# First stage of an eight-core hybrid attention and retention layer: whole-group loads, a reordered product list and bf16 bias tables

**Profiler page.** The page is one execution under the profiler, slowest core; times in us unless marked ns, Lnnn a source line. Parts: engine busy times, 40 slices in busy tenths (PEclk is TensorE's granted clock), DMA queues, the critical chain, the costliest instruction groups (busy, mean ns, idle before and its releaser), DMA issues.

```text
span 1269.0 us, 22355 instructions; the slowest of 8 cores (1257.6 to 1269.0 us)
## 1 busy us (share of the span) xinstructions
PE 1063.0 (84%) x6890; PEld 542.5 (43%) x7006; DVE 529.3 (42%) x1169; ACT 390.0 (31%) x615; POOL 571.6 (45%) x713
## 2 busy tenths in 40 slices
PE   2697899999469998887434699989998999989995
PEld 0454555444235555554312344434444444445342
DVE  0241434434557888888513004630364026700122
ACT  0121222322025777776412232223221321123000
POOL 6273655121004666667314573137422762246332
PEclk9898999999579999998567799999999999989998
DMA  9899975874235667664978694139522962047001
GB/s 149 136 136 159 157 121 104 196 155 140 61 107 137 144 162 181 162 159 110 206 178 208 116 153 87 59 85 155 93 83 75 151 124 84 34 85 132 1 34 51
DMA packets 94146, 154.42 MB, mean 122 GB/s; under 512 B 12012, under 2 KB 54248, under 8 KB 93008
## 3 DMA queue, kind: packets, MB, share of 16 engines
q0 software_dynamic: 31952, 74.24, 36.6%
q1 hardware_dynamic: 59768, 70.34, 19.9%
q10 hardware_dynamic: 2312, 8.41, 1.6%
HBM read 191.48 MB, written 35.68 MB: 179 GB/s over the span
## 4 chain that ended last, share of the span: by engine, by line
PE 68%; DMA 9%; POOL 6%; DVE 6%; issue 5%; ACT 2%; POOLq 1%; SPq 1%; DVEq 0%; ACTq 0%
PE pp L1694 18%; PE pp L1719 17%; PE pp L579 12%; PE pp L555 6%; PE pp L1667 4%; DMA arenaX<-w_in 2%; PE pp L1278 2%; DMA arenaZ<-ln2b 2%; DMA arenaY<-c_cs 2%; PE pp L1708 1%; POOL arenaX L844 1%; ACT arenaX L1355 1%; DVE arenaY L746 1%; DMA vp<-arenaY 1%; POOL arenaY L830 1%
## 5 line engine op out<-in xcount | busy, mean ns | idle before, releaser
L579 PE MATMUL pp<-arenaX,arenaY 128*128 128x512 bf16 (+2 forms) x1021 | 235.8, 373 | 19.1 <-DMA arenaX<-w_in 9.1
L1694 PE MATMUL pp<-arenaY 128*128 128x512 bf16 x998 | 231.7, 387 | 11.8 <-ACT arenaY L1774 9.6
L1719 PE MATMUL pp<-arenaX,arenaY 128*128 128x512 bf16 x1002 | 221.5, 379 | 1.3 <-issue 0.2
L1954 POOL TENSOR_TENSOR arenaY<-arenaY 128x512 bf16<-128x512 f32 x128 | 132.6, 1036 | 129.4 <-ACT arenaY L1791 128.8
L1694 PEld LDWEIGHTS pp<-arenaY 128*128 128x128 bf16 x1024 | 99.1, 99 | 128.6 <-issue 20.0
L579 PEld LDWEIGHTS pp<-arenaX,arenaY 128*128 128x128 bf16 x1080 | 98.5, 99 | 126.4 <-issue 35.2
L1719 PEld LDWEIGHTS pp<-arenaX,arenaY 128*128 128x128 bf16 x1024 | 99.6, 98 | 118.4 <-issue 0.4
L1355 ACT ACTIVATE arenaX<-pp,negm 128x1024 bf16<-128x1024 f32 x96 | 106.9, 1114 | 96.0 <-PE pp L1278 85.6
L1791 ACT ACTIVATE arenaY<-pp 128x512 f32<-128x512 f32 x128 | 76.4, 597 | 163.4 <-PE pp L1694 123.3
L830 POOL TENSOR_TENSOR arenaY<-arenaY 128x256 bf16<-128x256 f32 (+4 forms) x76 | 47.2, 622 | 152.6 <-DVE arenaY L746 152.0
L555 PE MATMUL pp<-arenaY,arenaX 128*128 128x512 bf16 x384 | 89.8, 392 | 27.3 <-DMA arenaY<-xt 23.9
(11 more groups left out here) (206 smaller groups left out, 1430.9 us busy)
## 6 DMA issues: line engine op xcount, KB each, us to landing
arenaY<-w_up POOLq DMA_DIRECT2D x64, 512.0 KB, 5.7
arenaY<-xt POOLq DMA_DIRECT2D x49, 256.0 KB, 7.1
arenaX<-VV SPq DMA_DIRECT2D x69, 130.0 KB, 3.7
arenaX<-w_down POOLq DMA_DIRECT2D x8, 1024.0 KB, 10.2
arenaX<-w_in POOLq DMA_DIRECT2D x28, 256.0 KB, 15.1
arenaX<-xt POOLq DMA_DIRECT2D x26, 256.0 KB, 7.6
arenaZ<-xo SPq DMA_DIRECT2D x10, 512.0 KB, 4.3
y_p<-arenaZ ACTq DMA_DIRECT2D x10, 512.0 KB, 2.6
```

What stands on the lines that cost most here:

```text
L579: ins = e.matmul(out[:, c0:512], lhsT=x_t[:, c, :], rhs=wj[j][:, c, c0:512], start=c == 0, stop=c == 7)
L1694: ins = e.matmul(ps[use % 4], lhsT=wup[rk % 4][:, k % 2, c, :], rhs=x1T[:, c, :], start=c == 0, stop=c == 7)
L1719: ins = e.matmul(ps[use % 4], lhsT=hT[:, c, t * 128:(t + 1) * 128], rhs=wdn[:, c, half * 512:(half + 1) * 512], start=c == 0, stop=c == 31)
L1954: e.tensor_tensor(out=hT[:, k, :], in0=relu_t[hk % 2], in1=relu_t[hk % 2], op=ALU.mult).then_inc(s_hT, 1)
```

**Starting point.**

| | us |
|---|---|
| median of 3 runs | 1280.02 (1277.82 to 1295.94) |
| profiled execution, span | 1269.0 (cores 1257.6 to 1269.0) |
| TensorE (PE) busy in the span | 1063.0, 84% |
| first stage, 0 to 325 us of the span: PE busy | 265.46 |
| first stage: idle before matmuls that wait for the DMA of x | 23.9 + 2.9 |
| first stage: the same for the DMA of w_in | 9.1 |

**Task.**

```python
def in_projection(x, w_in):
    u = jnp.einsum('btd,de->bte', x, w_in)          # 1024 -> 3584 = 7 blocks of 512
    q_a, k_a, v_a, q_r, k_r, v_r, g_r = jnp.split(u, offs, axis=-1)
...
def dilated_branch_prompt(q, k, v, window, dil, rel_bias):
    bias = rel_bias[t5_bucket(jnp.clip(rel, 0, sub_win) * dil)]
    logits = jnp.einsum('nbqhd,nbkhd->nbhqk', qb, kb) * HD_ATT ** -0.5 + bias
    ...
def retention_chunk(q, k, v, state):
    ...
    k_dec = k * jnp.exp(lg * (C - 1.0 - n))
    new_state = jnp.exp(lg * C) * state + jnp.einsum('bkhd,bkhv->bhdv', k_dec, v)
def reference(...):
    o_att = mix_dilations([dilated_branch_prompt(q_a, k_a, v_a, w, d, rel_bias)
                           for w, d in ((128, 1), (512, 4), (2048, 16))])
    o_ret, st_p = retention_prompt(rotary(q_r, pos_p), rotary(k_r, pos_p) * DK_RET ** -0.5, v_r)
    y_ret = retention_output(o_ret, g_r)
    x1 = layernorm(ALPHA * x + concat(o_att, y_ret) @ w_out)
    y = layernorm(ALPHA * x1 + relu(x1 @ w_up)**2 @ w_down)
```

**Change tried.** Host-side, x is laid out by groups of four tiles and by pairs of far tiles, w_in by blocks of 512 columns, and the rotary table by groups of four tiles in the order of use. A group of x, a pair of far tiles, a block of w_in and a group of the rotary table are each one DMA. The list `first` is built anew: attention's k and v of groups 0 and 1 come ahead of any retention work, then retention of near tiles 0 to 3, a far pair, near 4 to 7, a far pair; from group 2 on, far pairs stand between the dense products, up to group 6. The flips move from the halo tiles to the first 24 dense products of the own groups. The scratch tensor of the bias, its four read-back buffers and the mirror matrix are bf16.

```diff
-    tiles = near[0:4] + far[0:2]
-    for k in range(12):
-        tiles += near[4 + k:5 + k] + far[2 + 2 * k:4 + 2 * k]
+    tiles, first, kept = [], [], []
+
+    def dense(what, g):
+        if what == "v":
+            return [("unit", ("v", 4 * g + t)) for t in range(4)]
+        return [("unit", (what, g, c)) for c in range(4)] + [("squares", (what, g))]
+
+    def retained(some):
+        out = []
+        for t in some:
+            p = len(tiles)
+            tiles.append(t)
+            out.append(("unit", ("kr", p)))
+            if p >= 2:
+                out += [("kv", p - 2), ("state", p - 2)]
+            out.append(("unit", ("vr", p)))
+        return out
+
+    def pair():
+        i = len(kept)
+        kept.append(i)
+        return retained(far[2 * i:2 * i + 2]) + [("load_far", i + 2)]
+
+    first += dense("kT", 0) + dense("v", 0) + [("norm", ("kT", 0))] + dense("kT", 1) + [("table", 0), ("table", 1)]
+    first += dense("v", 1) + [("table", 2), ("table", 3), ("mask", 0), ("norm", ("kT", 1))]
+    first += retained(near[0:4]) + [("load_x", 2)] + pair() + retained(near[4:8]) + [("load_x", 3)] + pair()
+    for g in (2, 3):
+        first += dense("kT", g) + pair() + dense("v", g) + [("norm", ("kT", g))]
+        first += retained(near[4 * g:4 * g + 4]) + [("load_x", g + 2)] + pair()
+    for g in range(4, 8):
+        first += dense("kT", g)[0:4]
+        if g > 4:
+            first.append(("norm", ("qT", g - 1)))
+        first.append(("squares", ("kT", g)))
+        if len(kept) < 13:
+            first += pair()
+        first += dense("qT", g)[0:4] + [("norm", ("kT", g)), ("squares", ("qT", g))]
+        if len(kept) < 13:
+            first += pair()
+        first += dense("v", g)
+        if g < 7:
+            first.append(("load_x", g + 2))
+        if len(kept) < 13:
+            first += pair()
+        if len(kept) == 13 and ("kv", NHALO - 1) not in first:
+            first += [("kv", NHALO - 2), ("state", NHALO - 2), ("kv", NHALO - 1), ("state", NHALO - 1)]
+    assert len(kept) == 13 and len(tiles) == NHALO
...
+    flips, n = [], 0
+    for k, (what, x) in enumerate(first):
+        flips.append((what, x))
+        if what == "unit" and x == ("kT", 4, 0):
+            n = 1
+        elif n and n <= 24 and what == "unit" and x[0] in ("kT", "qT", "v"):
+            flips.append(("flip", n - 1))
+            n += 1
+    first = flips
...
-    xfar = [far_space[:, 1024 * i:1024 * (i + 1)].rearrange("p (c t) -> p c t", c=8) for i in range(4)]
+    xfar = [far_space[:, 2048 * i:2048 * (i + 1)].rearrange("p (s c t) -> p s c t", s=2, c=8) for i in range(2)]
...
-    FSC = dscr("FSC", [8, 1152], F32)
+    FSC = dscr("FSC", [8, 1152], BF16)
-    jflip = sb("jflipf", 128, F32)
+    jflip = sb("jflipb", 128, BF16)
...
-    hank = [samp_space[:, 256 * i:256 * (i + 1)] for i in range(4)]
+    Fb_sb = samp_space[:, 512:1088].bitcast(BF16)
+    hank = [samp_space[:, 128 * i:128 * (i + 1)].bitcast(BF16) for i in range(4)]
...
-    first = []
-    flips = list(range(24))
-    for p in range(NHALO):
-        todo = [("unit", u) for u in halo_units[p]]
-        if p >= 2:
-            todo[1:1] = [("kv", p - 2), ("state", p - 2)]
-        if p in near_at:
-            g, q = divmod(near_at.index(p), 4)
-            if q == 0:
-                todo.append(("squares", ("kT", g)))
-            if q == 1:
-                todo.append(("norm", ("kT", g)))
-            if q < 2 and g >= 1:
-                todo.insert(0, ("load_x", [4 * g + 4 + 2 * q, 4 * g + 5 + 2 * q]))
-        else:
-            todo.insert(0, ("far", far_at.index(p)))
-        if 4 <= p < 8:
-            todo.append(("table", p - 4))
-        if p == 8:
-            todo.append(("mask", 0))
-        if p >= 14 and flips:
-            todo.append(("flip", flips.pop(0)))
-        first.extend(todo)
-    for g in range(4, 8):
-        us = [("unit", u) for u in group_units[g - 4]]
-        todo = [("load_x", list(range(4 * g + 4, 4 * g + 8)) if g < 7 else [32])] + us[0:4]
-        if g == 4:
-            todo[2:2] = [("kv", NHALO - 2), ("state", NHALO - 2)]
-            todo[5:5] = [("kv", NHALO - 1), ("state", NHALO - 1)]
-        else:
-            todo.append(("norm", ("qT", g - 1)))
-        todo += us[4:8] + [("squares", ("kT", g)), ("taps", g - 4)] + us[8:10]
-        todo += [("norm", ("kT", g)), ("squares", ("qT", g))] + us[10:12]
-        first.extend(todo)
-    first += [("unit", u) for u in samp_units[0:3]] + [("norm", ("qT", 7))] + [("unit", u) for u in samp_units[3:]]
...
-        for p in range(4 * k, min(4 * k + 4, NT)):
-            kind, idx = tiles[p]
-            row = {"halo": idx, "own": NHALO + idx, "samp": NHALO + 16}[kind]
-            e.dma_start(out=cs_g[k % 2][:, p % 4, :], in_=c_cs[row * 128:(row + 1) * 128, :]).then_inc(s_cs[k % 2], 16)
+        e.dma_start(out=cs_g[k % 2].rearrange("p s d -> p (s d)"), in_=c_cs[k]).then_inc(s_cs[k % 2], 16)
...
-        w_in_v = w_in.rearrange("(c p) n -> p c n", p=128)
-
-        def load_cols(j, q):
-            e.dma_start(out=wj[j][:, 2 * q:2 * q + 2, :],
-                        in_=w_in_v[:, 2 * q:2 * q + 2, j * 512:(j + 1) * 512]).then_inc(s_winj[j], 16)
-
-        def load_x(k):
-
-            row = NFAR + k
-            if k >= 8:
-                e.wait_ge(s_pj, place[group_done(k // 4 - 2)] + 1)
-            e.dma_start(out=xg[k // 4 % 2][:, k % 4, :, :].rearrange("p c t -> p (c t)"), in_=xt[row]).then_inc(s_xg[k // 4 % 2], 16)
-
-        def load_far(k):
-            if k >= 4:
-                e.wait_ge(s_pj, place["vr", far_at[k - 4]] + 1)
-            e.dma_start(out=xfar[k % 4].rearrange("p c t -> p (c t)"), in_=xt[tiles[far_at[k]][1]]).then_inc(s_xfar[k % 4], 16)
-
-        for q in range(4):
-            load_cols(1, q)
-            load_x(q)
-        e.dma_start(out=identb, in_=c_ident).then_inc(s_identb, 16)
-        e.dma_start(out=hsel, in_=c_hsel).then_inc(s_identb, 16)
-        for j in (2, 4, 5):
-            for q in range(4):
-                load_cols(j, q)
-        for k in range(4):
-            load_x(4 + k)
-            if k < 3:
-                load_far(k)
-        e.wait_ge(s_const, 96)
+        def load_cols(j):
+            e.dma_start(out=wj[j].rearrange("p c n -> p (c n)"), in_=w_in[j]).then_inc(s_winj[j], 16)
+
+        def load_x(g):
+
+            if g >= 2:
+                e.wait_ge(s_pj, place[group_done(g - 2)] + 1)
+            if g == 8:
+                e.dma_start(out=xg[0][:, 0, :, :].rearrange("p c t -> p (c t)"), in_=xst).then_inc(s_xg[0], 16)
+            else:
+                e.dma_start(out=xg[g % 2].rearrange("p s c t -> p (s c t)"), in_=xgrp[g]).then_inc(s_xg[g % 2], 16)
+
+        def load_far(i):
+            if i >= 2:
+                e.wait_ge(s_pj, place["vr", far_at[2 * i - 3]] + 1)
+            e.dma_start(out=xfar[i % 2].rearrange("p s c t -> p (s c t)"), in_=xpair[i]).then_inc(s_xfar[i % 2], 16)
+
+        def load_taps(ks):
+            for k in ks:
+                b, dil = k // 3, DILS[k % 3]
+                src = bass.AP(cache, (b * 2048 + 2048 - 128 * dil) * 1024, [[dil * 1024, 128], [1, 1024]])
+                e.dma_start(out=taps[k], in_=src).then_inc(s_taps, 16)
+
+        load_x(0)
+        load_cols(1)
+        load_cols(2)
+        for dst, src in ((identb, c_ident), (hsel, c_hsel), (jflip, c_jflip)):
+            e.dma_start(out=dst, in_=src).then_inc(s_identb, 16)
+        load_x(1)
+        load_cols(4)
+        load_cols(5)
+        load_far(0)
+        load_far(1)
+        load_cols(0)
+        e.wait_ge(s_const, 80)
         for what, x in first:
             if what == "unit":
                 pool_combine(e, x)
-            elif what == "far":
-                if x + 3 < NFAR:
-                    load_far(x + 3)
-                if x < 12:
-                    load_cols((0, 3, 6)[x // 4], x % 4)
-            elif what == "load_x":
-                for k in x:
-                    load_x(k)
-            elif what == "taps":
-                b = x
-                if b == 0:
-                    e.wait_ge(s_pj, place["vr", far_at[-1]] + 1)
+                if x == ("kT", 3, 3):
+                    load_cols(3)
+                elif x == ("kT", 4, 3):
+                    load_cols(6)
+                elif x == ("kT", 5, 3):
                     e.wait_ge(s_fsc, 16)
                     e.wait_ge(s_tmm, 4)
-                for i, dil in enumerate(DILS):
-                    src = bass.AP(cache, (b * 2048 + 2048 - 128 * dil) * 1024, [[dil * 1024, 128], [1, 1024]])
-                    e.dma_start(out=taps[3 * b + i], in_=src).then_inc(s_taps, 16)
+                    load_taps(range(4))
+                elif x == ("kT", 6, 3):
+                    load_taps(range(4, 8))
+                elif x == ("kT", 7, 3):
+                    load_taps(range(8, 12))
+            elif what == "load_far" and x < 13:
+                load_far(x)
+            elif what == "load_x":
+                load_x(x)
```

(78 more changed lines are left out.)

**Predicted.** The first stage was taken as bound by loads early, then by TensorE. About 34 us saved, less 5 us for rotation and 2 us for flips, gave 27 us less than before: 1253 us, between 1237 and 1268.

**Outcome.** The edit cost 1.5% of the run time.

The changed kernel takes 1300.85 us (1298.3 to 1302.4) against 1280.43 us before; the ratio is 1.0147, with a 95% interval of 1.0109 to 1.0186. It is slower, and lies above the forecast's range. In some executions the cores of one die run at a lower granted clock and take some per cent longer; all ratios leave these out, while the medians given for the experiments are of all executions.

The account below looks back on a forecast made before the run.

Parts of the forecast that it names:

- the 24 flips fall within groups 4 and 5, beside stores on the same queue: 2 us: First stage, own groups: the moved flips, sharing a queue with stores, were to add 2 us.
- The early waits for loads: Early first stage, taken as bound by loads: 9.1, about 10 and perhaps 3 us of waits were to go.
- The 9.1 us for later w_in blocks: First stage: TensorE's idle time for later w_in blocks, 9.1 us, was to go behind some 28 us of dense products.
- The start: Wait of 23.9 us until the first x and w_in arrive; fewer, larger transfers were to give back perhaps 3.
- the 10 forecast for that stretch: Around 95 to 150 us: far pairs spread up to group 6 were to remove about 10 us of idle and slow time.
- The flips' matmuls: First stage: 48 float32 passes costing 15.8 us become 24 bf16 passes at about 170 ns, taking 4; 12 us go.
- The rotation in long runs of retention tiles: First stage: rotation with one pair of buffers is slower than TensorE's products in long retention runs, adding some 5 us.
- The later stages: Everything after the first stage was to keep its time.
- The wait at the barrier: TensorE's idle time at the first stage's barrier, 8.5 us, was to stay.
- The forecast's way to the other side: First stage: retention runs and packed flips wait 25 to 30 us more for rotation and read-back; time 1280 to 1285 us.
- within 2%: Whole kernel: outcome class of a time within 2% of the kernel before, given a chance of 0.42.

**Why the prediction was wrong.**

The forecast was 1253 us, 27 less than before; the time is 1300.85 us.

**The main cause.** The new list packs work that needs small transfers in flight into short stretches, where their landing time is no longer hidden. With the list of before put back, and all new loads and bf16 tables kept, the kernel takes 1270.25 us (0.9937 of before, against 1.0147): the list costs 27 us. Two transfers share this.

The larger part is the bias tables' read-backs. All 24 mirror matmuls (flips) follow one another, one per dense product of some 1.8 us, with four read-back buffers, so that a read-back has about 7 us; one landed in 6.2 us in the middle case, but in up to 21.7. TensorE waits 22.8 us for them. Leaving the flips packed but with eight buffers takes 1275.99 us, 19 us less. Spreading the flips over every fourth product takes 1274.96 us, 23 us less, and leaves 2.2 us of this wait.

The smaller part is the stores of v, with two buffers for each kind. With four and three buffers the kernel takes 1288.52 us, 11 us less. TensorE waits 14.8 us in flips behind ScalarE's copy of the last table, and this is the stores' doing too: with more buffers for v it fell to 0.6 us, and the wait for read-backs stayed at 23.0. ScalarE, which works in list order, is held at the evictions of v, and with a single PSUM bank for flips TensorE stops at the next flip. More buffers for v and spread flips together take 1264.47 us.

**The step that failed: "the 24 flips fall within groups 4 and 5, beside stores on the same queue: 2 us".** The place was seen and the price was not: 37.6 us of waits at flips, of which the 22.8 for read-backs were worth 19 to 23 us of time. The step gives no working for its 2 us. Four buffers of 7 us in all did not even cover the middle landing of the kernel before, 8.4 us (for tables of twice the bytes), and its longest was 16.4. There the landings were hidden: from 98.4 to 198.2 us a flip stood every 4.3 us on average, so that four buffers gave some 17 us.

**A term that was missing: the stores of v.** The sum has nothing for them. In the kernel before, a near tile's v product was followed by its retention products and two far tiles, and stores of up to 19.0 us went mostly unseen. In the changed kernel four v products take 7 us, and the chain holds stores of 16.7 us from 35.6 and 12.9 us from 53.1 on, with the DMA engines' share at 1.03 from 35 to 52 us and 0.86 from 52 to 66. TensorE has 20.5 us of work behind it at 45 us, against 12.5 before, and at 95 us 60.9, against 59.3: most of the early gain is lost again by then. In the own groups the flips among the v products turned the stores' wait into TensorE's.

**The early waits for loads: right in kind, and lost again.** The 9.1 us for later w_in blocks did go; with the old list on the new loads they are still 9.1, so the list did it. The start moved from 23.9 to 22.2 us, 1.7 of the 3 forecast. From 95 to 151 us TensorE is busy for 52.8 us, against 45.7, some 7 us gained of the 10 forecast for that stretch.

**The flips' matmuls: right mechanism, size off.** A saving of 12 us was forecast from 170 ns for a bf16 pass, a figure that nothing in the profile before shows; it had bf16 products of 256 columns at 272 and 287 ns. The 24 passes took 293 ns each, so 15.8 us became 7.0. With the bf16 tables alone the kernel takes 1273.39 us, 0.9961 of before: 5 us, between 1 and 9.

**The rotation in long runs of retention tiles: not seen.** The forecast added 5 us. The state-update matmuls wait 4.1 us for VectorE in the whole stage, and waited 4.9 us for GpSimd before, so nothing was added. **The later stages: right**, 945.5 us against 944.4. The wait at the barrier was to stay at 8.5 us and was 4.7.

**The clock took more than the flips gave.** TensorE is busy for 267.2 us in the first stage, more than before (265.0) although the flips are recorded with 9 us less. From 172 to 278 us the granted clock is 0.84 on average, before 1.00: after an idle gap of 11.6 us eight matmuls of 512 columns took 3.43 us at 0.51, the 1.2 GHz level, and then 1.89 us again at 1.00, 2.4 GHz. The same products take 262.2 us with the old list on the new loads, and 254.6 with more buffers for v and spread flips. So a gap costs more than its length. The forecast's way to the other side did name late read-backs, with 25 to 30 us of waits and 1285 us at most. It looked for them in rotation and read-back; the read-backs gave 22.8 us and the rotation nothing more than before, and neither the clock behind the gaps nor the stores of v are in it. The outcome, 1.5% slower, still lies "within 2%", which had a chance of 0.42, but the whole range lay below the time before.

**The loads.** In the first stage the GpSimd queue moved 26.0 MB in both kernels, in 18128 packets before and 6336 after, nearly three times as large. Its packets took 53.0% of 324.5 us before and 49.3% of 352 us after, 172 and 174 us. The pair with the same list and the same tables, the old list with bf16 tables on the old and on the new loads, has 184 and 170 us, so 172 and 184 us stand for the old loads in two profiles and a gain isn't clear of that scatter. The Trainium skill, "DMA: Bandwidth & Descriptors", section "Bandwidth", has the rule to batch DMAs to 1 MiB or more for at least 75% of peak. By that rule the change from 256 KB to 512 KB and 1 MB a transfer should have paid; here at most a few us showed, and the measurement decides.

**Left open.** Why a read-back of 64 KB takes 20.6 us at 176 us isn't settled. Stores of k (256 KB each) on the same queue, and two far pairs (512 KB each) and a w_in block (1 MB) on GpSimd's queue, are under way with it, and the DMA engines' share is 0.99 to 1.00 from 176 to 197 us, against 0.19 just after. So it is shown that the engines were full, not whose bytes it waited for. The same page of the Trainium skill says, under "Queues, rings and completion order", that a DMA engine takes turns between the queues' rows packet by packet. By that rule larger load packets could slow small transfers of the other queue. With the old list and bf16 tables the middle landing on the new loads, against the old, was 7.5 against 6.3 us for a v store to VV, but 6.1 against 8.0 for one to the output and 7.1 against 9.5 for a read-back, so no run here shows it. Open too is the wait that is left with more buffers for v and spread flips: 14.4 us of idle time behind one output store of 19.6 us.

**What to carry to other kernels.**

Before work that rides on a small transfer is moved, count the buffers in flight times the time between its uses, and set it against the longest landing in the profile, not the middle one. Filling an early gap by taking all products of one kind in a row moves the bound to their stores and buffers; a read-back or a store with two to four buffers wants its uses spread over the stage. And where a stage is bound by TensorE, price a new gap of several us at its length plus the half-clock stretch behind it. A wait is also worth following one step further than its first name: the flips that waited for ScalarE were waiting for stores.

**What was not expected of the hardware.**

More buffers for v and the spread flips add up almost exactly (0.84 and 1.77 points alone, 2.57 together), which fits stores and read-backs as waits one after the other, not one wait seen twice, though the intervals of some 0.3 points leave room for a small overlap. With eight read-backs under way each took longer to land, 13.2 us in the middle against 6.2, and the kernel was still 19 us faster than the changed one. A bf16 flip was recorded with 293 ns, but in a row of products the next one started 0.11 us after it (200.53 and 200.64 us in the changed kernel); the two float32 passes of a flip held the next product back by 0.43 us (106.24 to 106.67 us in the kernel before). So the records of short matmuls overlap, and their sum overstates what 24 flips cost: by this spacing, 24 times 0.32 us, some 8 us were saved (an estimate), and the 5 us of the bf16 tables alone, between 1 and 9, don't contradict it.
